# Expert row products with the token rows read from PSUM

## What was changed

The token rows of a tile are copied by ScalarE into two PSUM banks that are free at that time: for the first tile the two `acc` banks of the second tile, for the second tile two `ps` banks. The row products read them there. The product still reads the gathered slot from SBUF and writes the elementwise result back into that slot. TensorE's accumulation of the second tile, which overwrites the first copy, waits for the last product of the first tile.

```diff
             for j in range(NJ):
                 t = j // PR_HEADS
+                if j == PR_HEADS:
+                    pe.wait_ge(dve_steps, count_of(f"u used {PR_K * (NJ * i + j) - 1}"))
                 for k in range(PR_K):
...
+            act_x_row(i, 0)
             for h in range(PR_HEADS + 1):
...
                 if h == 4:
                     numerators(0)
+            act_x_row(i, 1)
             for j in range(NJ + 1):
...
+        def x_row(t):
+
+            return (acc[:, 2:4, :] if t == 0 else ps[:, 0:2, :]).rearrange("p a b -> p (a b)")
+
+        def act_x_row(i, t):
+
+            if t == 0:
+                act.wait_ge(dve_steps, count_of(f"x mix{i}"))
+            else:
+                act.wait_ge(act_steps, AC.n)
+            for half in range(2):
+                act.copy(x_row(t)[:, 512 * half:512 * half + 512], x_tok[:, t, 512 * half:512 * half + 512]).then_inc(act_steps, AC.step(f"x row {i}.{t}"))
+
         def dve_dots(i, j, k0, k1):
 
             t, b = j // PR_HEADS, j % 2
             if k0 == 0 and j >= 2:
                 dve.wait_ge(act_steps, count_of(f"gelu {i}.{j - 2}"))
+            if k0 == 0 and j % PR_HEADS == 0:
+                dve.wait_ge(act_steps, count_of(f"x row {i}.{t}"))
             for k in range(k0, k1):
                 g = PR_K * (NJ * i + j) + k
                 dve.wait_ge(sems[f"u_rows{g % U_SLOTS}"], 16 * (g // U_SLOTS + 1))
                 r = u_ring[:, g % U_SLOTS, :]
-                dve.tensor_tensor_reduce(r, r, x_tok[:, t, :], 1.0, 0.0, ALU.mult, ALU.add, dots[b][:, k:k + 1]).then_inc(dve_steps, VE.step(f"u used {g}"))
+                dve.tensor_tensor_reduce(r, r, x_row(t), 1.0, 0.0, ALU.mult, ALU.add, dots[b][:, k:k + 1]).then_inc(dve_steps, VE.step(f"u used {g}"))
```

## What the kernel has to compute

```python
def peer_ffn(x, w_q, subkeys, u_tab, v_tab):      # n = 128 tokens a block, 8 heads, top 16
    ...
    def block(xb):
        q = (xb @ w_q).reshape(n, PEER_HEADS, 2, PEER_HALF).astype(jnp.float32)
        s = jnp.einsum('nhpc,pkc->nhpk', q, sk)
        sv, si = lax.top_k(s, PEER_TOPK)
        cand = sv[:, :, 0, :, None] + sv[:, :, 1, None, :]
        ...
        fv, fi = lax.top_k(cand.reshape(n, PEER_HEADS, PEER_TOPK * PEER_TOPK), PEER_TOPK)
        eid = ...
        gw = jax.nn.softmax(fv, axis=-1)
        u = u_tab[eid]
        act = jax.nn.gelu(jnp.einsum('nhkd,nd->nhk', u, xb).astype(jnp.float32), approximate=False)
        coef = (gw * act).astype(x.dtype)
        return jnp.einsum('nhk,nhkd->nd', coef, v_tab[eid])
```

## The kernel as it stood

| | |
|---|---|
| time, median of 3 runs | 3234.8 us (3224.1 to 3235.73) |
| span of the profiled execution | 3284.5 us |
| busy: PE, DVE, ACT, POOL | 78%, 53%, 24%, 39% of the span |
| mean DMA rate over the span | 233 GB/s |
| gathers of the first and second table | 512 each, on POOL 1083 and 1160 ns in the mean |
| row products | 512 on DVE, 1226 ns in the mean |

### Its profile

The page is one execution under the profiler, slowest core; times in us unless marked ns, Lnnn a source line. Parts: engine busy times, 40 slices in busy tenths (PEclk is TensorE's granted clock), DMA queues, the critical chain, the costliest instruction groups (busy, mean ns, idle before and its releaser), DMA issues.

```text
span 3284.5 us, 29266 instructions
## 1 busy us (share of the span) xinstructions
PE 2566.6 (78%) x10643; PEld 1699.6 (52%) x10643; DVE 1748.4 (53%) x3404; ACT 797.3 (24%) x1422; POOL 1275.2 (39%) x1162
## 2 busy tenths in 40 slices
PE   8968676667567987666765667997778989988898
PEld 7836222222223754222222224985346979976697
DVE  0135665565663426556665654546964555545454
ACT  1112111111111402111111113334313343323333
POOL 0005777777774006777777772003640000000000
PEclk9879888898788998888988888998889999999899
DMA  6318999999897449999999994553013554531353
GB/s 223 128 58 285 338 357 360 352 361 371 321 348 277 116 131 362 363 343 368 349 362 328 351 367 160 180 199 90 0 47 127 180 199 154 193 129 52 103 180 128
DMA packets 322158, 766.83 MB, mean 233 GB/s; under 512 B 22016, under 2 KB 172448, under 8 KB 322016
## 3 DMA queue, kind: packets, MB, share of 16 engines
q0 software_dynamic: 150208, 546.77, 44.9%
q1 hardware_dynamic: 170576, 217.69, 20.3%
q10 hardware_dynamic: 1232, 0.50, 0.1%
HBM read 763.83 MB, written 1.05 MB: 233 GB/s over the span
## 4 chain that ended last, share of the span: by engine, by line
PE 46%; POOL 21%; DVE 13%; issue 9%; DMA 8%; ACT 2%; another core or an unknown queue 1%; ACTq 0%; DVEq 0%; POOLq 0%
PE ps L267 27%; POOL arena L1004 20%; PE acc L267 18%; DMA arena<-in_peer_u,arena 5%; DMA arena<-in_peer_v,arena 2%; DVE arena L969 2%; DVE arena L915 1%; DVE arena L917 1%; DVE arena L921 1%; DVE arena L1617 1%; PE ps L325 1%; DVE arena L919 1%; DVE arena L913 1%; POOL arena L1502 0%
## 5 line engine op out<-in xcount | busy, mean ns | idle before, releaser
L267 PE MATMUL acc<-arena 128*128 128x512 f32 (+2 forms) x2490 | 1125.9, 606 | 542.2 <-ACT arena L908 261.2
L267 PEld LDWEIGHTS acc<-arena 128*128 128x128 f32 (+1 forms) x2490 | 468.6, 196 | 1193.4 <-issue 842.2
L969 DVE CUSTOM_DVE_ANT_0 arena<-arena,x_tok 128x1024 f32<-128x1024 f32 x512 | 614.5, 1226 | 511.3 <-DMA arena<-in_peer_u,arena 471.6
L1004 POOL DMA_INDIRECT arena<-in_peer_u,arena x512 | 554.6, 1083 | 433.4 <-DVE arena L957 238.8
L1004 POOL DMA_INDIRECT arena<-in_peer_v,arena x512 | 593.8, 1160 | 198.5 <-issue 142.0
L299 DVE TENSOR_TENSOR lo_ring<-ring,hi_ring 128x2048 fp32r<-128x2048 f32 x132 | 302.0, 2289 | 332.6 <-ACT hi_ring L291 332.3
L267 PE MATMUL ps<-x_hi,hi_ring 128*128 128x256 f32 x1408 | 401.4, 285 | 11.6 <-DVE x_lo L1185 11.6
L267 PE MATMUL ps<-x_lo,hi_ring 128*128 128x256 f32 x1408 | 400.9, 285 | 0.0
L267 PE MATMUL ps<-x_hi,lo_ring 128*128 128x256 f32 x1408 | 400.9, 285 | 0.0
L291 ACT CAST hi_ring<-ring 128x2048 fp32r<-128x2048 f32 x132 | 251.0, 1903 | 438.8 <-PE ps L267 338.0
L267 PE MATMUL ps<-x_fm,ring 128*128 128x256 f32 (+2 forms) x1440 | 316.5, 381 | 5.8 <-DVE x_fm L484 2.2
(11 more groups left out here) (312 smaller groups left out, 2287.3 us busy)
## 6 DMA issues: line engine op xcount, KB each, us to landing
ring<-in_ffn_w SPq DMA_DIRECT2D x132, 1024.0 KB, 5.5
ring<-in_peer_w_q SPq DMA_DIRECT2D x16, 1024.0 KB, 5.3
ring<-in_mlstm_w_in SPq DMA_DIRECT2D x12, 1024.0 KB, 5.2
arena<-in_peer_u,arena POOLq DMA_INDIRECT x512
arena<-in_peer_v,arena POOLq DMA_INDIRECT x512
ring<-in_cv_w_in SPq DMA_DIRECT2D x8, 1024.0 KB, 5.3
ring<-in_rglru_w_in SPq DMA_DIRECT2D x8, 768.0 KB, 5.1
ring<-in_w_out SPq DMA_DIRECT2D x5, 1024.0 KB, 4.9
```

Of the source, the lines that this page charges most:

```text
L267: return pe.matmul(o, l, r, start=first, stop=last)
L969: dve.tensor_tensor_reduce(r, r, x_tok[:, t, :], 1.0, 0.0, ALU.mult, ALU.add, dots[b][:, k:k + 1]).then_inc(dve_steps, VE.step(f"u used {g}"))
L1004: pool.indirect_dma_start(ring_[:, g % slots, :], None, table, bass.IndirectOffsetOnAxis(ix[j % 4][:, k:k + 1].bitcast(U32), 0), element_o ...
```

## Timing with the edit

The kernel now needs 3.8% less time.

The changed kernel takes 3104.93 us (median of 4 runs, 3097.9 to 3106.66) against 3230.93 us before (4 runs, 3224.1 to 3235.73): a ratio of 0.9617, 95% interval 0.9586 to 0.9648, or 126 us less. That is outside the forecast range, on the fast side.

The account below looks back on a forecast made before the run. The prediction took the DMA engines as nearest limit, kept from it by GpSimd's held-up gather issue; of 42 us (share) or 61 us (rates) off 1370 us of gathering it took 43, predicting 3192 us, between 3165 and 3228.

Parts of the forecast that it names:

- the sign: Whole kernel: faster by over 0.5% with chance 0.73, within 0.5% 0.20, slower 0.07.
- the mechanism: Both expert stages: a PSUM operand stops products and GpSimd gathers holding each other up; GpSimd gets ahead, DMA engines bind.
- the size of the gain: Gathering in both expert stages, 1370 us: 42 us less by DMA share, 61 us by rates; 43 us taken.
- the best 47 us: Best stretch of gathering before the change: DMA share 0.98 at 369 GB/s, taken as what the DMA engines can reach.
- The gather waits for the product in progress: Expert stages: a gather begun during back-to-back products takes 1.99 us, about the product's remainder plus an undisturbed gather.
- a product with one PSUM operand does not hold it: Expert stages: expected from S5, where 128x512 products beside GpSimd take 0.66 us with a PSUM operand, 0.90 with two SBUF.
- the product's length doesn't change: VectorE in the expert stages: the row product stays near 1.22 us and isn't the limit.
- the four copies a stage on ScalarE cost nothing visible: ScalarE in each expert stage: four added copies lie under TensorE's projections and cost nothing.
- the gather taken as undisturbed: GpSimd in the expert stages: a gather alone was said to take 0.93 us.
- waits for ring slots: Expert stages: ring slots still wait for products and matmuls, given as reason to take 43 us.
- the rival: Expert-stage DMA queues already full at 0.95, PSUM reads slow products: near 3245 us; within 0.5% 0.20, slower 0.07.

## Looking back

### Why the forecast had the sign and the mechanism right and a third of the size

**The main cause.** A row product on VectorE with both inputs in SBUF makes a gather that GpSimd begins meanwhile wait for the product's end: up to 1.99 us in place of 0.94. The 1024 gathers took 1148.4 us of GpSimd before and 969.0 after the change, and the DMA rate in the expert stages rose from 352 to 407 GB/s (from 370 in a trace of ordinary length, as told below). The time fell by 126 us (ratio 0.9617, interval 0.9586 to 0.9648).

**How far this is shown.** With the token rows in PSUM for one of the two token tiles only, the kernel took 3159 us, and within the same execution the rate was 408 GB/s in the steps of that tile and 368 in the others. With both inputs in SBUF and the elementwise output in PSUM, for one of the two token tiles, it took 3222 us, the same as before. With all operands in SBUF and products half as wide (half of every dot product left out) it took 3103 us, and with full products that each wait for the one before, 3115 us; so it is neither PSUM nor SBUF traffic as such, but how long and how densely the products hold the gathers up. With the change in place and GpSimd slowed by a short memset behind each gather it took 3141 us; so it is GpSimd's issue that reaches the end.

Set side by side, the gathers' sum in the trace and the time go together, but not one for one:

| kernel | gathers, us in sum | time, us |
|---|---|---|
| changed | 969.0 | 3104.9 |
| products half as wide | 999.7 | 3102.6 |
| products wait for one another | 1032.3 | 3114.5 |
| the change for the first token tile only | 1049.2 | 3158.9 |
| products wait for one another, output in PSUM | 1065.2 | 3146.5 |
| output in PSUM for the second token tile, no wait | 1142.5 | 3222.5 |
| before | 1148.4 | 3227 to 3231 |

Where the holds lie in all steps, some 54 us more than the changed kernel's sum are nearly free, and each microsecond beyond that costs about one: 63 us more cost 10, 96 cost 42, 173.5 cost 118. With the rows in PSUM for one tile only, nearly all of the 80 us more lie in half of the steps; there they cost 54, so about 26 are free, half as much. So it also counts where the holds lie, and the sum alone does not order the kernels. An estimate of the free part from the same traces: a gather that isn't held starts 1.24 us after the one before and moves 128 rows of 4 KB, which at 409 GB/s takes 1.28 us; 0.04 us in 1024 gathers is about 40 us.

**The step that failed** is the size of the gain: "From a share of 0.95 to 0.98 the 1370 us shrink by 3%, 42 us; by the rates, 352.5 to 369 GB/s, by 61 us", of which it took 43 us. The 1370 us are the gathering parts of both expert stages, the share is the mean busy share of the DMA engines. It took the DMA share as the degree of filling, and the best 47 us of the trace as the ceiling. Both were wrong. The share went to 1.02 while the rate rose by 16%, and it stood at 0.98 and 0.99 in stretches at 368 and 374 GB/s: it does not tell how full the engines are. The changed kernel holds 409 to 410 GB/s, and slices of 14 us in the trace before the change already reached 403 to 411, while the best 47 us, about one step with its 16 products, showed 369. With 352.5 to 407 GB/s the same sum gives 1370 x (1 - 352.5 / 407) = 183 us. The traces differ by 188.6; the timed difference is 126 because the profiled execution before was itself 54 us above its median and the one after 9 us below. Of the timed 126 us the forecast 43 us was a third.

That trace misled at both ends of the sum. With only the elementwise output of one tile's products moved to PSUM, the kernel was timed like the one before (3222 us) and its trace was not a long one: its expert stages took 734 and 741 us from the first gather to the end of the last, where those of the trace before took 771 each and those of the changed kernel 676 and 678. It ran at 370 GB/s and a share of 0.98 over 330 to 900 us. So an execution of ordinary length already runs about where the forecast put the ceiling, and the room from 0.95 to 0.98 that it read was mostly that of one long execution; that this sum gave a gain at all was in part luck. From 370 to 407 GB/s it gives about 125 us, an estimate, near the 126 measured. What made the one execution long is open: its gathers' sum was only 6 us higher.

**The steps that held.** The gather waits for the product in progress (up to 1.99 us); a product with one PSUM operand does not hold it (0.94 us); the product's length doesn't change (1226 ns before, 1219 and 1220 after); the four copies a stage on ScalarE cost nothing visible (4.4 us of ScalarE in all, and the kernel with half as wide products, which has none of them, was only 2 us faster). One reading behind it was loose: the gather taken as undisturbed, 0.93 us from 531.12, had a product start at 531.40 while it ran. So a gather that began ahead of a product was not held there; the long ones shown begin behind a product's start. The forecast also expected waits for ring slots: GpSimd's waits for TensorE's use of a slot went from 48.0 to 78.4 us and those for a product from 43.1 to 46.5, which is what an engine that has got ahead looks like.

**What the rival got wrong.** The forecast's strongest way to no gain held that the DMA queues were already full at a share of 0.95, so that more gathers in flight would only lengthen each. Each did get longer: 8.6 us from issue to landing at the median of the second table's, against 6.3 in the kernel with one tile's output in PSUM, which is as slow as the one before (the trace before has no such figure). But the rate rose too, from 370 to 407 GB/s, so the queues had not been full.

The Trainium skill (SBUF — State Buffer, "Who interferes with whom") says that a VectorE instruction with two SBUF inputs contends with a GpSimd instruction that reads SBUF, and that one with at most one SBUF input, outside the 2-port performance modes, does not contend with GpSimd. The runs agree: moving an input to PSUM freed the gathers, which read their indices from SBUF, and moving the output did not. The same section says that `tensor_tensor` was not seen to stall DMA; for these indirect gathers a two-input product did, 1.99 us against 0.94.

### What to carry to other kernels

Where GpSimd issues gathers, look at them beside VectorE's two-input instructions: gathers of two lengths (0.94 and up to 1.99 us here), the long ones behind the start of such an instruction, are a hold that an operand in PSUM, shorter instructions, or even a gap between them takes away; a single added wait was worth 112 us of 3227. Size such a gain by the best rate that fine slices of the trace reach, not by the gap of the DMA share to 1. And before a sum is carried from a trace to the time, compare the profiled span with the timed median: here the span was 54 us longer, and the rate that it showed, 352 GB/s, was 18 under that of an execution of ordinary length.

### What the runs showed of the hardware that was not expected

- The DMA share exceeds 1 (1.02 at 407 GB/s) and says little of what is left: 0.95 went with 352 GB/s, 0.98 with 368, 1.02 with 407.
- Gathers of 128 rows of 4 KB ran at 407 GB/s over 330 to 900 us on one core, at 408 to 412 in 35 of 40 slices of that stretch. The Trainium skill (HBM Reference, "Specifications (TRN2)") gives about 425 GB/s for a core that streams alone; the best slices here stayed 13 GB/s under it.
- Two engines that hold each other up can fall into step: with products every 1.145 us a gather took two of them at the worst (2.29 us from start to start; 76 of 1024 gathers took over 1.9 us), and making the products start 1.38 us apart made the kernel 3.4% faster.
